# The D skip of a chunked state-space scan: from four VectorE operations on PSUM to four diagonal matmuls and a ScalarE copy

**Profile.** How to read it: one execution, slowest core, us unless ns; L and a number is a source line. 1 busy time by engine, 2 the same in 40 slices (tenths; PEclk the granted TensorE clock), 3 DMA queues, 4 the chain that set the end, 5 groups by cost and what they waited for, 6 DMA issues and landing times.

```text
span 1973.5 us, 28238 instructions; the slowest of 8 cores (1947.8 to 1973.5 us)
## 1 busy us (share of the span) xinstructions
PE 1185.3 (60%) x7966; PEld 745.9 (38%) x7966; DVE 924.4 (47%) x1939; ACT 766.3 (39%) x1665; POOL 480.3 (24%) x573
## 2 busy tenths in 40 slices
PE   6633278958877883536364545354453635689951
PEld 2222145634444442425343434343342532234420
DVE  0283312116766762656665666666565661122201
ACT  0183101116666762445353545354444541111111
POOL 1022100002224223332323241423333230112112
PEclk9755589988989986757575757566575757889975
DMA  7361051021211304102030202020110005358043
GB/s 218 107 181 34 4 122 11 1 31 24 28 22 28 38 6 49 28 8 37 1 44 1 33 12 33 12 29 15 17 28 1 12 1 86 35 72 106 1 96 117
DMA packets 118080, 85.38 MB, mean 43 GB/s; under 512 B 29732, under 2 KB 112548, under 8 KB 117926
## 3 DMA queue, kind: packets, MB, share of 16 engines
q0 software_dynamic: 82096, 37.88, 16.1%
q1 hardware_dynamic: 29592, 39.40, 6.9%
q10 hardware_dynamic: 6240, 6.29, 1.1%
HBM read 113.05 MB, written 8.39 MB: 62 GB/s over the span
## 4 chain that ended last, share of the span: by engine, by line
PE 44%; DVE 21%; DMA 10%; issue 9%; ACT 8%; POOL 5%; DVEq 1%; SPq 0%; POOLq 0%; ACTq 0%
PE ps L165 42%; DVE arena L191 12%; DVE arena L181 9%; ACT arena L178 6%; DMA arena<-w_in 5%; POOL arena L181 5%; PE ps L168 2%; ACT arena L196 2%; DMA arena<-ada_w 1%; DMA arena<-xP 1%; DVEq L120 1%; DMA arena<-xM 1%; DMA arena<-w_out 1%; POOL arena L197 1%; DMA arena<-xX 0%
## 5 line engine op out<-in xcount | busy, mean ns | idle before, releaser
L165 PE MATMUL ps<-arena 128*128 128x256 bf16 (+8 forms) x7062 | 1109.8, 322 | 477.4 <-DMA arena<-w_in 124.1
L165 PEld LDWEIGHTS ps<-arena 128*128 128x128 bf16 (+1 forms) x7062 | 677.8, 111 | 875.7 <-issue 595.5
L181 POOL TENSOR_TENSOR arena<-arena 128x256 bf16<-128x256 bf16 (+6 forms) x393 | 336.2, 870 | 955.1 <-DVE arena L181 510.4
L191 DVE SCALAR_TENSOR_TENSOR arena<-ps,arena 128x64 f32<-128x64 f32 (+5 forms) x900 | 396.3, 446 | 254.6 <-ACT arena L178 98.4
L178 ACT ACTIVATE arena<-arena 128x1 f32<-128x1 f32 (+10 forms) x686 | 331.8, 484 | 417.3 <-POOL arena L181 153.3
L181 DVE TENSOR_TENSOR arena<-arena 128x256 bf16<-128x256 bf16 (+9 forms) x430 | 231.7, 562 | 263.1 <-ACT arena L178 115.7
L168 PE MATMUL ps<-arena 128*128 128x128 bf16 x904 | 115.4, 265 | 274.6 <-DVE arena L191 126.0
L181 DVE TENSOR_TENSOR arena<-ps,arena 128x512 f32<-128x512 f32 (+3 forms) x199 | 131.8, 665 | 218.2 <-PE ps L165 180.0
L196 ACT COPY arena<-ps 128x384 bf16<-128x384 bf16 (+3 forms) x303 | 145.2, 519 | 147.5 <-PE ps L165 97.8
L168 PEld LDWEIGHTS ps<-arena 128*128 128x128 bf16 x904 | 77.2, 114 | 315.1 <-issue 310.2
L178 ACT ACTIVATE arena<-ps,arena 128x256 f32<-128x256 f32 (+2 forms) x248 | 153.1, 617 | 97.9 <-PE ps L165 97.3
(11 more groups left out here) (19 smaller groups left out, 46.1 us busy)
## 6 DMA issues: line engine op xcount, KB each, us to landing
arena<-w_in POOLq DMA_DIRECT2D x36, 512.0 KB, 7.4
arena<-xX SPq DMA_DIRECT2D x16, 512.0 KB, 4.2
arena<-ada_w SPq DMA_DIRECT2D x6, 1024.0 KB, 8.5
arena<-ada_w ACTq DMA_DIRECT2D x6, 1024.0 KB, 7.0
arena<-w_in POOLq DMA_DIRECT2D x24, 256.0 KB, 4.4
arena<-xP SPq DMA_DIRECT2D x8, 512.0 KB, 4.3
arena<-xM SPq DMA_DIRECT2D x8, 512.0 KB, 4.1
arena<-tcs SPq DMA_DIRECT2D x2, 2048.0 KB, 21.3
```

The costliest lines, as they stand in the source:

```text
L165: return self.op("pe", lambda e: e.matmul(out, lhsT=lhsT, rhs=rhs, start=start, stop=stop), reads, writes)
L181: return self.op(eng, lambda e: e.tensor_tensor(out=out, in0=in0, in1=in1, op=op), reads, writes)
L191: return self.op(eng, lambda e: e.scalar_tensor_tensor(out=out, in0=in0, scalar=scalar, in1=in1, op0=op0, op1=op1), reads, writes)
```

**Timings so far.**

| what | us |
|---|---|
| two timed runs | 1976.05 and 2038.56 (median 2007.31) |
| the profiled execution: time / span of its slowest core | 1975.1 / 1973.5 |
| spans of the eight cores | 1947.8 to 1973.5 |
| busy: PE / DVE / ACT / POOL | 1185.3 / 924.4 / 766.3 / 480.3 |
| window 1041.9 to 1072.0 (`out_chunk`, prompts): PE / DVE / ACT / POOL busy, of 30.1 | 12.44 / 17.30 / 12.30 / 12.53 |
| window 1072.0 to 1102.0 (`out_chunk`, latents): PE / DVE / ACT / POOL busy, of 30.0 | 9.22 / 17.16 / 11.83 / 8.53 |

**Computes.**

```python
# per head, chunk of 128 tokens, and direction:
y_diag = einsum("bclgn,bcsgn,bgrcls,bcsgrp->bclgrp", cc, bc, lmat, xdt)    # inside the chunk
y_off  = einsum("bclgn,bcgrpn,bgrcl->bclgrp", cc, states_in, exp(acs))     # from the incoming state
y = y_forward + flip(y_backward)
y = y + xs * d_skip[:, None]                         # the D skip: one scalar per head
y = grouped_rmsnorm(y * silu(z), ssd_norm_w, 8) @ w_branch_s
```

**Modification.** For each group GpSimd builds four 128x128 diagonal matrices, each the identity times one head's D. In sC TensorE adds `Dm @ x` as a third matmul into the accumulation of each head, ScalarE copies the 128x256 result from PSUM to `y`, and the four D-skip operations of VectorE go. Dependences on `y` are kept for each head (`yH`), so that an operation on one head waits for the previous operation on that head.

```diff
+    yH = [[Tile("yA%d_%d" % (i, h), yA[i][:, h * 64:(h + 1) * 64]) for h in range(4)] for i in range(2)]
+    Dm2 = [S.alloc("Dm%d" % i, [4, 128], BF16) for i in range(2)]
...
     for g in range(8):
         wt = wg2[g % 2]
+        Dm = Dm2[g % 2]
+        for h in range(4):
+            S.ts("pool", Dm[:, h, :], identb[:], rows[:, 128 + g * 4 + h:129 + g * 4 + h], ALU.mult, [identb, rows], [Dm])
...
-                    S.mm(py[:, pyo + h * 64:pyo + (h + 1) * 64], w_[:, 4 + h, :], xdc_[c][:, 1, h * 64:(h + 1) * 64], False, True,
+                    S.mm(py[:, pyo + h * 64:pyo + (h + 1) * 64], w_[:, 4 + h, :], xdc_[c][:, 1, h * 64:(h + 1) * 64], False, False,
                          [w_, xdc_[c]], [py])
+                    S.mm(py[:, pyo + h * 64:pyo + (h + 1) * 64], Dm[:, h, :], xbc_[c][:, h * 64:(h + 1) * 64], False, True,
+                         [Dm, xbc_[c]], [py])
...
-                for h in range(4):
-                    S.stt("dve", y[:, hs], xbc_[c][:, hs], rows[:, 128 + g * 4 + h:129 + g * 4 + h], py[:, pyo + h * 64:pyo + (h + 1) * 64],
-                          ALU.mult, ALU.add, [xbc_[c], rows, py], [y])
+                S.cp("act", y[:], py[:, pyo:pyo + 256], [py], [y] + yh)
...
-                        S.stt("dve", y[:, hs], po[:, hs], scO[:, c, g * 4 + h:g * 4 + h + 1], y[:, hs], ALU.mult, ALU.add,
-                              [po, scO, y], [y])
...
+                        S.stt("dve", y[:, hs], po[:, off + h * 64:off + (h + 1) * 64], scO[:, c, sc0 + h:sc0 + h + 1],
+                              y[:, hs], ALU.mult, ALU.add, [po, scO, yh[h]], [yh[h]])
...
-                S.tt("pool", y[:], y[:], zsc_[c][:], ALU.mult, [y, zsc_[c]], [y])
+                S.tt("pool", y[:], y[:], zsc_[c][:], ALU.mult, yH[i2] + [zsc_[c]], [y] + yH[i2])
```

More of the change, by code:

```diff
@@ L895, in sC @@
                     S.mm(po[:, 256:512], CT[:, tc0:tc0 + 128], sic_[c][1][:], True, True, [CT, sic_[c][1]], [po])
-                y = yA[i2]
-                for h in range(4):
-                    hs = slice(h * 64, (h + 1) * 64)
-                    S.stt("dve", y[:, hs], xbc_[c][:, hs], rows[:, 128 + g * 4 + h:129 + g * 4 + h], py[:, pyo + h * 64:pyo + (h + 1) * 64],
-                          ALU.mult, ALU.add, [xbc_[c], rows, py], [y])
-                if has_f:
+                y = yA[i2]; yh = yH[i2]
+                S.cp("act", y[:], py[:, pyo:pyo + 256], [py], [y] + yh)
+                for (has, off, sc0) in ((has_f, 0, g * 4), (has_b, 256, 32 + g * 4)):
+                    if not has:
+                        continue
                     for h in range(4):
                         hs = slice(h * 64, (h + 1) * 64)
-                        S.stt("dve", y[:, hs], po[:, hs], scO[:, c, g * 4 + h:g * 4 + h + 1], y[:, hs], ALU.mult, ALU.add,
-                              [po, scO, y], [y])
[L906 to L910, removed]
+                        S.stt("dve", y[:, hs], po[:, off + h * 64:off + (h + 1) * 64], scO[:, c, sc0 + h:sc0 + h + 1],
+                              y[:, hs], ALU.mult, ALU.add, [po, scO, yh[h]], [yh[h]])
             def sD():
                 y = yA[i2]
-                S.tt("pool", y[:], y[:], zsc_[c][:], ALU.mult, [y, zsc_[c]], [y])
+                S.tt("pool", y[:], y[:], zsc_[c][:], ALU.mult, yH[i2] + [zsc_[c]], [y] + yH[i2])
                 st = st2[i2]
-                S.act(jk[:], y[:], AF.Square, [y], [jk, st], accum=st[:, 0:1])
+                S.act(jk[:], y[:], AF.Square, [y] + yH[i2], [jk, st], accum=st[:, 0:1])
                 S.act(st[:, 1:2], st[:, 0:1], AF.Ln, [st, epsb], [st], bias=epsb[:, 0:1], scale=1.0 / 256)
                 S.act(st[:, 2:3], st[:, 1:2], AF.Exp, [st], [st], scale=-0.5)
-                S.act(ynk[i2][:], y[:], AF.Copy, [y, st], [ynk[i2]], scale=st[:, 2:3])
+                S.act(ynk[i2][:], y[:], AF.Copy, [y, st] + yH[i2], [ynk[i2]], scale=st[:, 2:3])
             def sE():
```

**Effect.** Run time went down by 3.9%.

The changed kernel takes 1900.06 us (median of 12 runs, 1889.32 to 2014.76) against 1973.17 us for the kernel before, timed beside it. The ratio is 0.9614, 95% interval [0.9584, 0.9643]: of 1973 us about 76, where 42 were forecast. Executions in which one die ran at a lowered clock are in the medians and spans, but not in the ratios of this study, and gains in us are worked out from the ratios.

What follows compares the result with a forecast made beforehand. VectorE's order was taken to bound latent steps, and a GpSimd and ScalarE loop prompt steps at 6.0 us. Two latent steps at 1.5 us plus 2.3 us drain, 5.3 us times eight groups, gave 1975 less 42, about 1934 us (1902 to 1966).

Steps and rivals of the forecast that it cites:

- two latent steps at 1.5 us: Output stage: two full latent steps per group each fall from 7.5 to about 6.0 us, saving 1.5 us each.
- the drain at 2.3 us: End of each group: the last two chunks' operations follow one another, copy waits behind ScalarE's normalisation; about 2.3 us saved.
- VectorE's order set the latent steps: Output stage, latent chunks: VectorE's sequence from exponential to the two additions releasing the next makes a step about 7.5 us.
- the gaps between its operations: VectorE's per-head operations, 0.28 us long at 0.375 us pitch, each wait for the one before because all write one tile.
- a loop through GpSimd and ScalarE: Prompt chunks: exponential, GpSimd's products, ScalarE's normalisation and next cast, recurring after 5.96 us, stop the gain.
- the copy fits where ScalarE waits for GpSimd: ScalarE's new copy falls into the 2.61 us in which ScalarE waits for GpSimd.
- the diagonals are hidden: Building the diagonals on GpSimd at each group's start should be hidden; no time counted for it.
- The way to the other side: Copy lands after exponential and matmuls, VectorE's operations start about 1.5 us later per step, gain lost: about 1980 us.
- I expect prompt steps to stay at 6.0 us: Output stage, prompt chunks: the GpSimd and ScalarE loop is left as it is, so these steps gain nothing.
- The pitch of 0.25 us between operations that don't wait: VectorE's eight remaining per-head operations, with dependences by head, estimated at 0.25 us each, so 1 us less.
- If the prompt steps shorten as well: Alternative case: prompt steps of the output stage also get shorter, with the kernel near 1905 us.

**Why the prediction was too small.**

Forecast were 42 us of gain (1934 us), 5.3 us in each of eight groups: two latent steps at 1.5 us and the drain at 2.3 us. Measured were about 76 us (a ratio of 0.9614, 1900.06 against 1973.17 us).

The main cause of the measured 76 us is that VectorE's part of nearly every step of the output stage became shorter, by two means that stand in for one another. Its per-head operations no longer wait each for the one before (a pitch of 0.19 us between starts instead of 0.39 us, with operations of the same 0.28 us), and four of them are gone. With the dependences by head alone, and all operations kept, the kernel took 0.966 of the time before (67 us less); with the D skip moved to diagonal matmuls and a ScalarE copy alone, and `y` one tile as before, 0.9733 (53 us less); with both 0.9614. What stops the sum is a second loop, from a chunk's exponential through GpSimd's two products, ScalarE's normalisation and the next cast to the next exponential, at about 5.8 us a step. When the product that GpSimd and VectorE compute by halves was kept as two tiles, so that GpSimd no longer waited for VectorE's half, steps of the changed kernel fell from 5.79 to 5.43 us, while those of the kernel before stayed at 6.0 and 7.5 us: there VectorE held them, after the change that loop does.

Point by point:

- Right: that VectorE's order set the latent steps, that the gaps between its operations came from all of them writing one tile, and that a loop through GpSimd and ScalarE would take over. The Trainium skill's page "VectorE: DVE Perf Modes", under "The DRAIN you can't avoid", states that for eight tensor_copy operations a semaphore after each cost nothing extra, and its rules for kernel authors advise to minimise the count of chained VectorE operations and not their semaphores. For these short operations the measurement differs from that advice and decides: every operation still signals a semaphore in both kernels, and with the same operations and only the waits moved the pitch halved, which alone gave 67 us.
- Right: that the copy fits where ScalarE waits for GpSimd, and that the diagonals are hidden. ScalarE still waited 2.11 us for GpSimd after the copy (0.37 us) of a latent step. The four matrices (0.60 us each on GpSimd) are built while ScalarE normalises a group's last chunk and TensorE starts on the next group; from the start of the last transposes to the next group's first exponential it took 48.6 to 49.7 us before and 48.4 to 49.3 us after. The way to the other side, a copy so late that the gain is lost, did not come about: VectorE's operations did wait for the copy, 55.6 us in all, and the gain came all the same.
- The step that failed: "I expect prompt steps to stay at 6.0 us", with which the sum left out the first half of each group's stage. The prediction took the GpSimd loop, from a step that recurred every 5.96 us, as the bound of prompt steps. But there two limits lay within 0.3 us of each other: GpSimd's recurrence showed the period of the whole pipeline, which VectorE set, while the loop by itself needs 5.78 us. The trace of before had it: in a step of 6.03 us the loop's own parts add up to 5.78 us, and the exponential waited 0.42 us for VectorE. And in the steps in which the pipeline fills, the normalisation is not yet, or only in part, in flight (the first one starts after the exponential of chunk 2), so that loop isn't closed. From the exponential of chunk 1 to that of chunk 2 the time fell from 7.91 to 6.45 us, to that of chunk 3 from 6.03 to 5.51, and over the next two prompt steps together by 0.43. These are 2.4 us a group that the forecast put at zero, some 19 us over eight groups, the largest part of the 34 us by which it was short.
- Mis-sized: two latent steps at 1.5 us each (they gave 1.72 and 1.88), because the floor is 5.8 us and not 6.0, and the drain at 2.3 us (it gave 2.7). These are 1.0 us more a group, about 8 us in all. The pitch of 0.25 us between operations that don't wait, an estimate that no run shows, was measured at 0.19 us.
- The prediction named this outcome as an alternative: "If the prompt steps shorten as well, it would be near 1905 us". It gave no reason why they might, and the sum went by the other case.
- The sum by the measured terms: 2.4 in prompt steps, 3.6 in latent steps and 2.7 in the drain make 8.7 us of the 9.16 us by which a group's period fell; eight periods make 73 of the 76 us. The remaining 0.4 us a group is in part that medians of the pieces don't add up to the median of the whole: between the output stages the mean fell by 0.25 us, within the scatter given above, and no cause was traced. TensorE's granted clock is no rival: the drain ran at 0.50 in both kernels, and with the dependences by head alone a group that ran at 0.50 from its second exponential on took as long as the others.

How much the fold (diagonal matmuls and copy) adds on top of the dependences by head is at the edge of what was measured: the ratios are 0.9614 and 0.966, their intervals overlap slightly, and a group's period differs by 0.4 us (97.58 and 97.97). Four operations taken off VectorE are worth little once its part of a step is below the other loop.

**What to carry to other kernels.**

When several small operations of one engine write slices of one buffer, look at the spacing of their starts against their length; a spacing longer than the length can be a wait on the previous one's completion, as it was here (0.39 against 0.28 us), and naming the slices as separate tiles then removes it without touching the work. Two engines that each write half of a tile lose time the same way, which counts where their loop sets the step: after this change, and not before it (a ratio of 0.9976). Before a bound is taken from a loop's recurrence, add up that loop's own parts: the recurrence alone is the period of whatever is slowest, and the steps of fill and drain, where part of the loop is missing, want a line of their own in the sum.

**What the runs showed of the hardware.**

- Two VectorE operations of 128x64 elements that don't wait for each other start 0.19 us apart although each is shown to last 0.28 us; with a wait on the previous one in between, the distance is 0.39 us.
- GpSimd's 128x512 product got slower when it ran beside VectorE's product of the same form: 1153 ns on the mean of 64 in the changed kernel, 1298 ns with the two no longer in sequence; in the kernel before, 1150 and 1297 ns by the same edit. This gave back part of what the earlier start brought.
